# Differential attention: score products of the two maps interleaved

### Which function is being tuned?

```python
def one(qs):
    qa, qb = qs
    p1 = softmax(einsum('bhqd,bhkd->bhqk', qa, k1) * scale, axis=-1)
    p2 = softmax(einsum('bhqd,bhkd->bhqk', qb, k2) * scale, axis=-1)
    return einsum('bhqk,bhkd->bhqd', (p1 - lam * p2), v)
```

### What was edited?

TensorE waits once per unit for both exponentials of the previous unit, issues the products of map 0 and map 1 alternately, and signals once, after the last product. VectorE waits for that one signal ahead of each of its two maxima.

```diff
                     def score(u):
                         t, h = units[u]
-                        for s in range(2):
-                            if u:
-
-                                pe.wait_ge(expd, 2 * u - 1 + s)
-                            for a in range(1 if t == 0 else 2):
-                                for m, (x, y) in enumerate(PRODUCTS):
+                        if u:
+
+                            pe.wait_ge(expd, 2 * u)
+                        for a in range(1 if t == 0 else 2):
+                            for m, (x, y) in enumerate(PRODUCTS):
+                                for s in range(2):
                                     out, k0, n = (view(s, 1), NT * P, P) if t == 0 else (view(s, NT)[:, a], a * HK, HK)
                                     last = T.matmul(out, qT(t, h, s, x), kT(h, s, y, k0, n), start=(m == 0), stop=(m == 2))
-                            last.then_inc(scored, 1)
+                        last.then_inc(scored, 1)
...
                         for s in range(2):
                             v = 2 * u + s
-                            dve.wait_ge(scored, v + 1)
+                            dve.wait_ge(scored, u + 1)
                             V.tensor_reduce(nmax[:, v:v + 1], view(s, nk), AX.X if nk == 1 else AX.XY, ALU.max,
                                             negate=True).then_inc(maxed, 1)
```

### Where does the old version spend its time?

One profiled execution on the slowest core, in us unless ns is written; L12 is line 12 of the kernel. 1 busy time (PEld: TensorE's weight loads), 2 busy tenths in 40 slices (PEclk: granted clock), 3 DMA queues, 4 the chain that ended last, 5 costly groups with the idle time before them and its releaser, 6 DMA issues. The chain is left out here.

```text
span 1718.0 us, 23422 instructions
## 1 busy us (share of the span) xinstructions
PE 1447.2 (84%) x8501; PEld 1099.9 (64%) x8502; DVE 893.3 (52%) x1518; ACT 599.0 (35%) x1030; POOL 202.2 (12%) x167
## 2 busy tenths in 40 slices
PE   4699999947599899589998499988997886999960
PEld 1588888847466545366665499987994454666640
DVE  1411212175458363545665747537984755645548
ACT  2311212143345202134554641116773122544433
POOL 1100000021000013220110200000000251101126
PEclk9899999979799899789999699997997997999985
DMA  7466654640100450348996522210005316978863
GB/s 289 182 223 229 235 198 173 180 93 1 33 1 1 167 178 25 159 167 299 387 395 234 199 74 75 74 44 10 1 2 175 121 42 252 344 286 307 325 211 130
DMA packets 81565, 280.10 MB, mean 163 GB/s; under 512 B 12456, under 2 KB 35728, under 8 KB 59440
## 3 DMA queue, kind: packets, MB, share of 16 engines
q1 hardware_dynamic: 70496, 239.15, 38.8%
q0 software_dynamic: 10096, 36.33, 6.0%
q10 hardware_dynamic: 864, 3.15, 0.4%
HBM read 249.00 MB, written 34.85 MB: 165 GB/s over the span
## 5 line engine op out<-in xcount | busy, mean ns | idle before, releaser
L548 PEld LDWEIGHTS psum<-exact 128*128 128x128 f32 x1920 | 236.2, 191 | 46.9 <-issue 46.9
L548 PE MATMUL psum<-exact 128*128 128x258 f32 x1920 | 246.0, 287 | 13.1 <-PEq L393 13.1
L2001 PE MATMUL psum<-exact,exact 128*128 128x512 f32 x912 | 230.6, 408 | 1.9 <-DVE exact L2145 1.9
L2001 PEld LDWEIGHTS psum<-exact,exact 128*128 128x128 f32 x912 | 171.2, 188 | 54.9 <-issue 17.2
L2296 PE MATMUL psum<-exact,exact 128*128 128x256 f32 x1440 | 176.1, 285 | 5.5 <-DVE exact L2403 5.5
L2296 PEld LDWEIGHTS psum<-exact,exact 128*128 128x128 f32 x1440 | 175.1, 194 | 5.9 <-DVE exact L2403 5.9
L836 PE MATMUL psum<-higher 128*128 128x512 f32 x400 | 174.0, 595 | 2.7 <-PEq L763 1.4
L2010 PE MATMUL psum<-lower,higher 128*128 128x512 f32 x304 | 141.1, 607 | 0.9 <-issue 0.3
L836 PEld LDWEIGHTS psum<-higher 128*128 128x128 f32 x400 | 75.8, 191 | 95.5 <-issue 93.9
L2154 DVE TENSOR_TENSOR exact<-higher,exact 128x2048 fp32r<-128x2048 f32 x40 | 91.7, 2292 | 55.2 <-ACT exact L2101 55.2
L618 DVE COPY lower<-psum 128x258 f32<-128x258 f32 x40 | 17.1, 426 | 155.9 <-PE psum L548 155.9
(11 more groups left out here) (331 smaller groups left out, 2178.5 us busy)
## 6 DMA issues: line engine op xcount, KB each, us to landing
lower<-in_moe_w SPq DMA_DIRECT2D x56, 1024.0 KB, 8.4
higher<-in_ada_w SPq DMA_DIRECT2D x48, 1024.0 KB, 4.9
higher<-in_moe_w SPq DMA_DIRECT2D x40, 1024.0 KB, 7.8
y_rows<-higher SPq DMA_DIRECT2D x32, 512.0 KB, 5.7
higher<-in_ev_w_in SPq DMA_DIRECT2D x15, 1032.0 KB, 6.9
higher<-in_od_w_in SPq DMA_DIRECT2D x12, 1024.0 KB, 4.9
lower<-mod_rows SPq DMA_DIRECT2D x14, 512.0 KB, 8.5
higher<-in_ev_w_out SPq DMA_DIRECT2D x4, 1536.0 KB, 12.8
```

Of the source, the lines that this page charges most:

```text
L548: last = T.matmul(bank(g % W_BANKS)[:, 0:cw], a, b[:, k], start=(k == 0 and m == 0), stop=(k == KD - 1 and m == 2))
L2001: last = T.matmul(bank(2), a[:, k, :], w, start=(k == 0 and m == 0), stop=(k == KD - 1 and m == 2))
```

### What were the times without the change?

| quantity | value |
|---|---|
| time, median of 3 runs | 1723.41 us (1720.35 to 1723.74) |
| profiled execution, span from first to last instruction | 1718.0 us |
| attention units of the change, from first to last score and after | 1170.9 to 1298.0 us |
| TensorE busy there | 123.87 of 127.10 us |
| VectorE busy there | 107.02 us |
| ScalarE busy there | 90.79 us |
| granted TensorE clock there | 0.92 |

### Faster or slower?

Run time went up by 0.82%.

| quantity | before | after |
|---|---|---|
| time, median of 5 runs each | 1720.35 us | 1733.52 us |
| ratio, 95% interval | | 1.0082 (1.0061 to 1.0102) |
| profiled execution, span | 1718.0 us | 1731.8 us |
| first score to the last output's square | 1170.9 to 1299.7, 128.8 us | 1168.8 to 1310.2, 141.4 us |

The account below looks back on a forecast made before the run. The prediction took TensorE to bound the 32 long attention units before the change. It added 32 x 0.73 = 23 us and some 5 us for eight short units: 1723 + 28 = 1751 us, 8 times in 10 between 1735 and 1780.

Parts of the forecast that it names:

- The chain: Long units: scores, maxima, exponentials and next scores become one chain, 1.19 + 2.52 + 0.05 = 3.76 us, 0.44 more than before.
- The reading of the kernel before: Long units before the change: TensorE bounds at 3.32 us a unit; exponentials release no score, being ready in time.
- Such gaps cost clock: Long units: TensorE's idle gaps lower the clock; at half clock the chain is 4.34 us, 1.02 more; 0.73 more on average.
- The short units: Eight short attention units: some 5 us more in all, 0.6 us each, an estimate.
- The price of no overlap: Long units, if pairs did not overlap: six more products, 0.79 us a chain; 44 us in all, 1768 us.
- The case for a gain: Long units: with early releases VectorE sets 3.07 us, gaining 8 us: 1715 us; chance of over 0.2% faster 0.04.

### Why the direction was right and the size wrong

The main cause of the loss is the joined wait. With the products in their old order and two signals, but one wait for both exponentials ahead of a unit's scores, the kernel took 1737.14 us, 1.0084 times the kernel before; the whole change has 1.0082. With the alternation kept and map 1's scores put in two buffers, so that the wait for the previous unit's second exponential fell away, it took 1713.22 us; the same kernel with one buffer took 1735.71 us (both leave out the fifth key tile of the weights, to free banks).

- **The chain was right.** The prediction said that scores, maxima, exponentials and the next scores become one chain of 1.19 + 2.52 + 0.05 = 3.76 us, against 3.32 us before. The trace shows 3.76 us from unit to unit, with TensorE idle 0.80 us ahead of each unit's scores until ScalarE is done. That twelve products in pairs take as long as six of one map was an assumption; 1224.28 - 1223.09 = 1.19 us bears it out. The Trainium skill, "TensorEngine Tiling (Array Packing)", Key Properties, says that different tiles of the array can load weights and multiply in parallel; the trace agrees, as both maps' first products start at 1223.09 us.
- **The reading of the kernel before was wrong in one point.** The prediction took TensorE alone as the limit there and said that the exponentials release no score, being ready in time. But map 1's scores were released by the second exponential in each of the 27 long units after the fifth, 0.05 us after its sum (1221.77 against 1221.72 us); no idle time showed it, because map 0's products were running. The sum did not suffer, as it took the 3.32 us from the trace. But this is where the cost comes from: the joined wait moved that wait from map 1's first product to map 0's, which had started 0.39 us before the exponential's end and now starts 0.05 us after it, 0.44 us a unit.
- **The step that failed was "Such gaps cost clock".** It added the clock's loss to the chain: 0.73 us a long unit in place of 0.44, 23 us in place of 14. The granted clock was 1.00 from 1181.70 to 1290.76 us, with a gap of 0.80 us in every unit. The reading came from a stretch of 8.5 us at the end, where the clock averaged 0.75 before the change; taken apart, it shows 1.00 until 1293.5 us, through the first gaps, and 0.50 after 1293.9. After the change the short units had full clock until 1302.5 us, with TensorE busy in only 3.46 of 5.50 us. Gaps of this size did not lower the clock in the long units. In the profiles of all six kernels, with gaps in the long units and without, the clock, once it had risen to full in the first units, stayed there until the short ones, and fell among those; what lowered it there was not tried.

The kernel before, split windows of the short units (stretch, length, busy time of PE, PEld, DVE, ACT and POOL, granted clock, DMA):

```profile
1289.00:1293.50 4.50, 3.93 (x28) 3.17 (x27) 4.18 (x20) 3.88 (x22) 0.00 (x0) 1.00 0.01 2
1293.90:1298.00 4.10, 3.76 (x16) 2.91 (x15) 3.24 (x13) 2.85 (x17) 0.00 (x0) 0.50 0.01 4
```

- **The short units were mis-sized too**: 5 us were set down, 0.6 us for each as an estimate, and the eight cost 19.4 - 18.6 = 0.8 us.
- Without the clock's share the sum was 32 x 0.44 = 14 us, which with 0.8 for the short units is 15; measured were 13.2 us between the medians. In the profiles the difference lies in the first five units, which cost nothing more, 20.46 us against 20.57, where five times 0.44 would be 2.2. That is in part luck of the clock, which was at full from 1181.70 us on after the change and still at 0.50 up to 1187.00 us before it; with the joined wait alone, where it rose as late as before, the first five took 1191.84 - 1169.36 = 22.48 us. The forecast of 28 us was twice too large, and 1751 us, with a range from 1735, missed the measured 1733.52.
- **The price of no overlap was too high.** The prediction put six more products, if the pairs did not overlap, at 0.79 us a unit. With the joined wait and signal kept but the products back in the old order the unit took 4.16 us, 0.40 more than with pairs, because the old order overlapped the halves already: map 1's first product started 0.40 us after map 0's.
- **The case for a gain named its condition well.** The prediction held that with earlier releases VectorE would set the pace at 3.07 us; with the second buffer the units came every 3.05 us, and the time was 0.9954 times that of before (0.9933 to 0.9976). That VectorE alone sets this pace is not shown, as TensorE still had small waits. The change as made did not have the condition.

### What carries over to other kernels?

A reordering that makes an engine quicker can force its waits together; before making it, add up the circle from a buffer's write through its readers to its next write, and compare it with the time per turn that the kernel has now. Here the circle was 3.76 us against 3.32, and TensorE's gain turned into idle time. An engine that is always busy can still be waiting on a semaphore: look where each instruction starts against the event that it waits for, and not at idle time alone. Overlapping the two maps paid here once the buffer that is read last had a second copy.

### What did the runs show of the hardware?

- Products on opposite halves of the rows overlap though they are not neighbours in the program. In the old order, six of map 0 and then six of map 1, map 1's first product started at 1221.77 us, 0.44 after map 0's first and 0.40 ahead of map 0's last (1222.17). The Trainium skill, "TensorE: Matmul & The Clock Gate", Part 3, says that matmuls start and end strictly in program order; in this trace the starts don't, and the measurement decides. Twelve products took 1.58 us in the old order (1.54 where the exponentials were waited for ahead of all of them) and 1.15 in pairs.
- A gap of 0.80 us in every 3.76 us, and in every 4.16 us with the joined wait and the old order, left the granted clock at 1.00 for over 100 us.
